# Two transformer blocks on one core: where the DVE takes its modulation tiles and value blocks in the first block's feed-forward net

## Chip, cores and metric

The kernel runs on one core of a Trainium2 chip. The metric is the device time of one execution in microseconds (us), as the median of several executions; an execution with the profiler on gives the trace. Engines are named as the profile names them: PE is TensorE (matrix products; PEld its weight loads), DVE is VectorE, ACT is ScalarE, POOL is GpSimd and SP is SyncE, which here only issues transfers from HBM.

## What is computed

The reference, in fp32, for 256 tokens of width 2048. Both blocks are modulated by six vectors, each a product of a 2048-vector with a 2048 x 2048 part of `w_mod` or `w_ada`:

```python
def first_block(x, c, ...):
    mod = silu(c) @ w_mod + b_mod                       # 2048 -> 6 x 2048
    sh_m, sc_m, g_m, sh_f, sc_f, g_f = split(mod, 6)
    h = rmsnorm(x, mix_pre_w) * (1 + sc_m) + sh_m
    x = x + g_m * rmsnorm(hybrid_mixer(h), mix_post_w)
    h = rmsnorm(x, ffn_pre_w) * (1 + sc_f) + sh_f
    u = causal_dwconv3(h @ w_up, ffn_conv_w)            # 2048 -> 2 x 5632, three taps over the tokens
    g, val = split(u, 2)
    y = (silu(g) * val) @ w_down                        # 5632 -> 2048
    return x + g_f * rmsnorm(y, ffn_post_w)

def second_block(x, c_2, ...):
    shift1, scale1, gate1, shift2, scale2, gate2 = split(silu(c_2) @ w_ada + b_ada, 6)
    h = rms_norm(x, norm1_w) * (1 + scale1) + shift1
    ...                                                 # pooling branch, attention branch, merge, w_o
    f = square(relu(h2 @ w_ff1)) @ w_ff2
    return x + gate2 * f
```

The change lies in the first block's `conv_ffn` (the "first net").

## The kernel before

**One weight load.** Every weight is fp32 and is used as a sum of two fp32r parts. SP brings 1 MB (128 x 2048) into one of four buffers `raw`. ACT rounds half of it, a *unit*, into `WH` (`round_unit`, L1097), DVE subtracts to get the rest into `WL` (`rest_unit`, L1516, called the *difference* here), and PE waits for that (`s_lo`) and multiplies by both parts. There are four `WH`/`WL` buffers, so ACT may round a unit when PE has finished the unit four before it.

**Slots.** The program is written out by hand as a list `SLOTS` with one weight load in each; every engine walks through the same list. In slot s, DVE does in this order: the two differences of the load that PE uses in slot s+1, the later work on jobs that ended in earlier slots (`results`, which calls `behind(n, lag)` for each job that ended `lag` slots ago, the largest lag first), and then the modulation tiles that the table `STREAM` puts there. ACT does the roundings and then its own `results`.

**The first net.** It begins with an opening part (`O_UP`, eight loads) beside the normalisation. Then `L_FFN` lists 132 loads: `w_up` for feature blocks f = 1 to 4 (32 loads), `w_down` group 0 (12), `w_up` f = 5 to 7 (24), `w_down` group 1 (12), `w_up` f = 8 to 10 (24), `w_down` group 2 (12), `w_down` group 3 (16). In `w_up` and in groups 0 to 2 the tokens are the rows of the result (`run_tokens`, L845 to L847; jobs `upt` and `downt`). An `upt` job has four loads of four 128-row blocks; a `downt` job has three loads of four, four and three blocks, so a group has 12 slots and 44 blocks. Each block is six matmuls of 512 columns.

**After an `upt` job.** DVE turns its result in 32 x 32 blocks from PSUM into `tmps` (view `TT`, L1629, lag 1). POOL then carries `tmps` with 16 small transfers into `UR` (L2094, `carry`), half 0 (`UF[0]`) for a gate job and half 1 (`UF[1]`) for a value job; this is counted by `s_tb`, 256 for each carry. Gate blocks (jobs below 11): ACT scales into `ug`, DVE adds two taps (`s_gc`), ACT does Silu. Value blocks (jobs from 11 up): at lag 5 to 8 ACT waits for the carry and scales one of four blocks into `uv` (L1205), DVE adds two taps and multiplies by `ug` (L1539, L1541, L1647; `s_up`); one slot later each, ACT rounds it into `FB` (L1200) and DVE takes the rest (L1553).

**After a `downt` job.** Group 0 is copied into `SUM1` by ACT, groups 1 and 2 are added by DVE (L1654, lag 1). In group 2, DVE also turns each finished sum into a buffer `TURNED1[f]` (L1659), and POOL carries it back. The buffers are used before, so DVE first waits until they are free: `TURNED1` is `tmps`, `UF[0]`, `UF[1]`, `ug`, and the first of them waits for the last carry out of `tmps` (`s_tb` at 256 x 20).

**Modulation tiles.** `mod` multiplies one 1 MB tile of `w_mod` or `w_ada` with the vector and sums (L1523, DVE). A tile takes a place in the same ring of four `raw` buffers. `spread(loads, mods)` mixes tiles evenly into a list of loads. 48 of them stand in the first net.

Of the kernel before, what the change touches and what calls it, by code (L numbers as in the profile page):

```python
# [253 lines left out]
def spread(loads, mods):  # L254
    out, at = [], 0
    for k, l in enumerate(loads):
        out.append(("load", l))
        while at < len(mods) and (at + 1) * len(loads) <= (k + 1) * len(mods):
            out.append(("mod",) + mods[at])
            at += 1  # L260
    return out
# [16 lines left out]
STREAM += spread(L_ALR + L_CONV[0:1], _mm1[0:3]) + spread(L_CONV[1:14], _mm1[3:15]) + spread(L_CONV[14:], _mm1[15:27])  # L278
STREAM += spread(L_R[0:7], _mm1[27:34])
STREAM += spread(L_R[7:], _mm1[34:35]) + spread(L_OUT[0:2], _mm1[35:36]) + spread(L_OUT[2:15], _mm1[36:48]) + spread(L_OUT[15:] + O_UP, [])  # L280
STREAM += spread(L_FFN[0:40], mod_tiles(0, 80)) + spread(L_FFN[40:48], [])
STREAM += spread(L_FFN[48:124], mod_tiles(1, 16, 0)) + spread(L_FFN[124:] + O_PROJ, [])
STREAM += spread(L_PROJ[0:7], []) + spread(L_PROJ[7:] + L_V2, _mm2[0:14])
STREAM += spread(L_AUP[0:10], []) + spread(L_AUP[10:], _mm2[14:16]) + spread(L_GA, _mm2[16:26])
STREAM += spread(L_GB + L_WO[0:12], _mm2[26:48]) + spread(L_WO[12:] + O_FF1, [])
# [42 lines left out]
def build(nc, A, out):  # L328
    with ExitStack() as ctx:
# [97 lines left out]
        TT = tmps[:, :, :].rearrange("p a t -> p (a t)")  # L427
        UF = [UR[:, half, :, :].rearrange("p a t -> p (a t)") for half in range(2)]
        SUM1 = [Y2[:, 4 * f:4 * f + 4, :].rearrange("p a t -> p (a t)") for f in range(4)]
        TURNED1 = [TT, UF[0], UF[1], ug[:, :, :].rearrange("p a t -> p (a t)")]  # L430
        y2 = Y2[:, :, :].rearrange("p a t -> p (a t)")
        uo = y2[:, 0:8 * (T + 2)].rearrange("p (j t) -> p j t", j=8)
        co = y2[:, 8 * (T + 2):8 * (T + 2) + 2 * T].rearrange("p (b t) -> p b t", b=2)
# [650 lines left out]
        def scalar():  # L1084
# [48 lines left out]
            def behind(n, lag):  # L1133
# [47 lines left out]
                elif j.kind == "upt" and j.i < 11 and 5 <= lag < 10:  # L1181
                    for q, part in ((lag - 6, "silu"), (lag - 5, "scale")):
                        i0 = 4 * (j.i - 1) + q
                        if part == "silu" and q >= 0:
                            S.wait_ge(s_gc, i0 + 1)
                            S.activation(ug[:, q, :], ug[:, q, :], ACT.Silu).then_inc(s_us, 1)
                        elif part == "scale" and q < 4:
                            S.wait_ge(s_tb, 256 * (2 * j.i - 1))
                            if i0 >= 4:
                                S.wait_ge(s_up, i0 - 3)  # L1190
                            S.activation(ug[:, q, :], UR[:, 0, q, :], ACT.Copy,
                                         scale=col("ffn_conv_w", 3 * (i0 + 4) + 2)).then_inc(s_gt, 1)
                elif j.kind == "upt" and j.i >= 11 and 5 <= lag < 10:
                    for q, part in ((lag - 6, "high"), (lag - 5, "scale")):
                        i0 = 4 * (j.i - 12) + q
                        if part == "high" and q >= 0:
                            S.wait_ge(s_up, i0 + 1)
                            if i0 + 4 >= 22:
                                S.wait_ge(s_unit, JOB_ENDS[DOWN_LAST[(i0 + 4) // 11 - 2]])
                            S.copy(FB[(i0 + 4) // 11 % 2][:, (i0 + 4) % 11, 0:T], uv[:, i0 % 2, :]).then_inc(s_fh, 1)  # L1200
                        elif part == "scale" and q < 4:
                            S.wait_ge(s_tb, 256 * (2 * j.i - 22))
                            if i0 >= 2:
                                S.wait_ge(s_f, i0 - 1)
                            S.activation(uv[:, i0 % 2, :], UR[:, 1, q, :], ACT.Copy,  # L1205
                                         scale=col("ffn_conv_w", 3 * (i0 + 48) + 2)).then_inc(s_vt, 1)
                elif j.kind == "downt" and j.g == 0 and lag == 1:
                    S.wait_ge(s_unit, JOB_ENDS[n])
                    S.copy(SUM1[j.i], PS[BY_TOKENS[n] % 2][:, :]).then_inc(s_da, 1)
                elif j.kind == "down" and j.g == 3 and lag == (2 if j.i < 14 else 1):  # L1210
                    wait_taken(S, n)
                    if j.i == 0:
                        S.wait_ge(s_eff, EFF_GATE_FFN)
                    elif j.i == 2:
                        load_logs()
                    y_squares(1, j.i, Y2[:, j.i, :], eff[:, 32 + j.i:33 + j.i])
                elif j.kind == "ga" and lag == 2 and j.i % 2:
                    wait_taken(S, n)
                    g = gt[:, j.i % 4 - 1:j.i % 4 + 1, :]
                    S.activation(g, g, ACT.Sigmoid).then_inc(s_gas, 1)  # L1220
                elif j.kind == "gb" and lag == 2:
                    wait_taken(S, n)
                    S.activation(gt[:, 0, :], gt[:, 0, :], ACT.Sigmoid).then_inc(s_gbs, 1)
                elif j.kind == "bup" and lag == 2:
                    S.wait_ge(s_mm, j.i + 1)
                    S.copy(MG[:, j.i, 0:T], M[:, j.i, :]).then_inc(s_mh, 1)
                elif j.kind == "wo" and lag == 1:
                    wait_taken(S, n)
                    if j.i >= 2:
                        S.wait_ge(s_yadd, 30 + j.i - 1)  # L1230
                    if j.i == 4:
                        load_logs()
                    S.activation(gt[:, j.i % 2, :], X[:, j.i, :], ACT.Square).then_inc(s_ysq, 1)
                elif j.kind == "ff1t" and lag == 1:
                    S.wait_ge(s_unit, JOB_ENDS[n])
                    if j.i == 3:
                        S.wait_ge(s_f2, 4)
                    else:
                        S.wait_ge(s_ft, j.i - 3)
                    S.activation(RELU, PS[BY_TOKENS[n] % 2][:, :], ACT.Relu).then_inc(s_ra, 1)  # L1240
                    S.wait_ge(s_ra, j.i - 2)
                    S.activation(RELU, RELU, ACT.Square).then_inc(s_rr, 1)
                elif j.kind == "ff1t" and lag == 6:
                    S.wait_ge(s_fb, 256 * (j.i - 2))
                    b = 4 * j.i % 16
                    S.copy(FC[j.g % 2][:, 0, b:b + 4, :], FD[j.g % 2][:, 1, b:b + 4, :]).then_inc(s_f2h, 4)
                elif j.kind == "ff2t" and j.g == 0 and lag == 1:
                    S.wait_ge(s_unit, JOB_ENDS[n])
                    if j.i < 2:
                        S.wait_ge(s_mod, MOD_COUNT[1, 95])  # L1250
                    elif j.i == 2:
                        S.wait_ge(s_f2o, 2)
                    S.copy(SUM[j.i], PS[BY_TOKENS[n] % 2][:, :]).then_inc(s_ta, 1)
                elif j.kind == "ff1" and lag == 2:
                    S.wait_ge(s_f2r, j.i - 7)
                    S.copy(FC[j.g % 2][:, 0, j.i % 16, :], gr[:, j.i % 3, :]).then_inc(s_f2h, 1)
# [110 lines left out]
                        S.activation(AB, AB, ACT.Exp).then_inc(s_hact, 1)  # L1367

            def results(s):
                for lag in (9, 8, 7, 6, 5, 4, 3, 2, 1):  # L1370
                    for n in DONE[s - lag]:
                        behind(n, lag)

# [131 lines left out]
        def vector():  # L1505
# [76 lines left out]
            def behind(n, lag):  # L1582
# [48 lines left out]
                elif j.kind == "upt" and j.i < 11 and 5 <= lag < 9:  # L1631
# [1 line left out]
                    i0 = 4 * (j.i - 1) + q  # L1633
                    V.wait_ge(s_gt, i0 + 1)
                    taps_from_0(ug[:, q, :], UR[:, 0, q, :], lambda c: col("ffn_conv_w", 3 * (i0 + 4) + c)).then_inc(s_gc, 1)
                elif j.kind == "upt" and j.i >= 11 and 5 <= lag < 10:
                    if lag > 5:
                        i0 = 4 * (j.i - 12) + lag - 6
                        V.wait_ge(s_fh, i0 + 1)
                        rest(FB[(i0 + 4) // 11 % 2][:, (i0 + 4) % 11, :], uv[:, i0 % 2, :]).then_inc(s_f, 1)  # L1640
                    if lag < 9:
                        q = lag - 5
                        i0 = 4 * (j.i - 12) + q
                        V.wait_ge(s_vt, i0 + 1)
                        step(taps_from_0(uv[:, i0 % 2, :], UR[:, 1, q, :], lambda c: col("ffn_conv_w", 3 * (i0 + 48) + c)))
                        V.wait_ge(s_us, i0 + 1)
                        V.tensor_tensor(uv[:, i0 % 2, :], uv[:, i0 % 2, :], ug[:, q, :], ALU.mult).then_inc(s_up, 1)  # L1647
                elif j.kind == "downt" and j.g and lag == 1:
# [5 lines left out]
                    V.tensor_tensor(total, total, PS[BY_TOKENS[n] % 2][:, :], ALU.add).then_inc(s_dv, 1)  # L1654
                    if j.g == 2:
                        V.wait_ge(s_dv, 4 + j.i + 1)
                        V.wait_ge(*((s_tb, 256 * 20), (s_gc, 40), (s_up, 40), (s_up, 40))[j.i])
                        for half in range(2):
                            ins = V.transpose(turned(TURNED1[j.i])[:, half, :, :, :], half_rows(total, half))  # L1659
                        ins.then_inc(s_dt, 1)  # L1660
# [259 lines left out]
                    heads(2 * (s - AT_NORM2 - 1) + half)  # L1920

            def results(s):
                for lag in (9, 8, 7, 6, 5, 4, 3, 2, 1):
                    for n in DONE[s - lag]:
                        behind(n, lag)

# [285 lines left out]
```

## Time and profile before

| | us |
|---|---|
| median of 3 executions (lowest, highest) | 2472.98 (2472.69, 2473.2) |
| the profiled execution, its own time | 2473.39 |
| its span in the trace | 2471.7 |
| PE busy | 2433.2 (98%) |
| DVE busy | 1908.5 (77%) |
| ACT busy | 1220.0 (49%) |
| POOL busy | 383.9 (16%) |

The granted clock of PE is full (1.0) throughout. Busy time alone says little here: PE's matmuls overlap in the profile (each 512-column one is shown with 0.39 us, and the next begins 0.23 us later), so the places that count are those where PE's row shows an idle time in front of a matmul, and what released it. A timeline row gives the start, the length, engine, line, operation and operands of an instruction (or of several alike in a row, xN), and in square brackets the engine's idle time before it and what ended that.

### The profile page before, as it was taken

How to read it: one execution, taken by the hardware profiler on the slowest of the kernel's cores; microseconds unless marked ns; L12 is line 12 of the kernel's file. 1: busy time of each engine (PE TensorE's matmuls, PEld its weight loads, DVE VectorE, ACT ScalarE, POOL GpSimd, SP SyncE). 2: the span in 40 equal slices, each digit the busy share in tenths (PEclk: the TensorE clock that was granted, in tenths of full speed). 3: DMA queues.
4: the chain of work that ended last, by engine and by line, in shares of the span. 5: the costliest groups of instructions: out<-in, count | busy, mean ns of one | idle time of the engine just before them, and what ended most of it. 6: DMA issues, size and time to landing. Idle time of an engine off the chain costs nothing.

```text
span 2471.7 us, 34060 instructions
## 1 busy us (share of the span) xinstructions
PE 2433.2 (98%) x13372; PEld 2107.6 (85%) x13376; DVE 1908.5 (77%) x2287; ACT 1220.0 (49%) x1592; POOL 383.9 (16%) x669
## 2 busy tenths in 40 slices
PE   7899999999999999999999999999999999999999
PEld 4699999988888888879988888888998888888887
DVE  6879999969976887889968688998777645545555
ACT  4354545545554544545545566554455544435433
POOL 0000000014412412443000000000003402203214
PEclk9999999999999999999999999999999999999999
DMA  9988898678987888988559677987679856656665
GB/s 382 408 349 307 325 357 325 221 256 291 293 285 256 296 295 293 293 269 289 187 197 330 230 288 259 325 320 289 205 250 342 286 200 207 209 199 207 209 206 162
DMA packets 242050, 673.43 MB, mean 272 GB/s; under 512 B 23345, under 2 KB 66353, under 8 KB 201697
## 3 DMA queue, kind: packets, MB, share of 16 engines
q1 hardware_dynamic: 219794, 645.06, 74.1%
q0 software_dynamic: 21664, 24.85, 3.8%
q8 instruction: 106, 1.74, 0.3%
q10 hardware_dynamic: 432, 1.35, 0.2%
q14 instruction: 54, 0.44, 0.1%
HBM read 647.58 MB, written 2.10 MB: 263 GB/s over the span
## 4 chain that ended last, share of the span: by engine, by line
PE 91%; DMA 4%; DVE 3%; issue 1%; ACT 1%; POOL 0%; SPq 0%; DVEq 0%; ACTq 0%
PE PS L845 15%; PE PS L847 15%; PE PS L846 15%; PE PM L707 12%; PE PM L710 6%; PE PM L694 5%; PE PM L695 5%; PE PM L696 5%; DMA raw<-in_w_mod 3%; PE PS L745 2%; PE PS L741 2%; PE PS L742 2%; DVE WL L1516 1%; PE PM L760 1%; PE PS L797 1%
## 5 line engine op out<-in xcount | busy, mean ns | idle before, releaser
L1516 DVE TENSOR_TENSOR WL<-raw,WH 128x1024 fp32r<-128x1024 f32 (+2 forms) x841 | 993.7, 1200 | 451.5 <-ACT WH L1097 449.9
L1097 ACT CAST WH<-raw 128x1024 fp32r<-128x1024 f32 (+2 forms) x841 | 859.4, 1032 | 901.7 <-PE PS L847 572.7
L1523 DVE CUSTOM_DVE_ANT_0 raw<-raw,cb 128x2048 f32<-128x2048 f32 x192 | 438.1, 2282 | 19.4 <-DMA raw<-in_w_mod 17.3
L845 PE MATMUL PS<-WH,H 128*128 128x512 f32 x992 | 386.1, 389 | 0.0
L847 PE MATMUL PS<-WH,H 128*128 128x512 f32 x992 | 385.9, 389 | 0.0
L846 PE MATMUL PS<-WL,H 128*128 128x512 f32 x992 | 385.9, 389 | 0.0
L2094 POOL DMA_DIRECT2D UR<-tmps x320 | 184.4, 584 | 702.0 <-DVE tmps L1629 674.2
L2094 POOL DMA_DIRECT2D FD<-TU x208 | 119.8, 584 | 953.5 <-DVE TU L1737 938.2
L707 PE MATMUL PM<-H,WH 128*128 128x512 f32 x832 | 262.4, 397 | 0.1
L845 PEld LDWEIGHTS PS<-WH,H 128*128 128x128 f32 x992 | 186.2, 188 | 38.8
L846 PEld LDWEIGHTS PS<-WL,H 128*128 128x128 f32 x992 | 186.2, 188 | 38.6
L847 PEld LDWEIGHTS PS<-WH,H 128*128 128x128 f32 x992 | 186.2, 188 | 38.6
L710 PEld LDWEIGHTS PM<-H,WL 128*128 128x128 f32 x832 | 156.3, 188 | 36.9
L845 PE MATMUL PS<-WH,FC 128*128 128x512 f32 x480 | 186.7, 389 | 0.0
L846 PE MATMUL PS<-WL,FC 128*128 128x512 f32 x480 | 186.7, 389 | 0.0
L847 PE MATMUL PS<-WH,FC 128*128 128x512 f32 x480 | 186.7, 389 | 0.0
L710 PE MATMUL PM<-H,WL 128*128 128x256 f32 x832 | 163.5, 278 | 0.0
L694 PE MATMUL PM<-H,WH 128*128 128x256 f32 (+1 forms) x528 | 150.5, 285 | 0.0
L695 PE MATMUL PM<-H,WH 128*128 128x256 f32 (+1 forms) x528 | 149.3, 283 | 0.0
L696 PE MATMUL PM<-H,WL 128*128 128x256 f32 (+1 forms) x528 | 149.3, 283 | 0.0
L707 PEld LDWEIGHTS PM<-H,WH 128*128 128x128 f32 x832 | 126.9, 189 | 0.6 <-issue 0.3
L845 PE MATMUL PS<-WH,FB 128*128 128x512 f32 x264 | 103.1, 390 | 4.1 <-DVE WL L1516 4.1
(384 smaller groups left out, 4176.4 us busy)
## 6 DMA issues: line engine op xcount, KB each, us to landing
raw<-in_w_ff SPq DMA_DIRECT2D x128, 1024.0 KB, 5.1
raw<-in_w_in SPq DMA_DIRECT2D x110, 1024.0 KB, 6.3
raw<-in_w_mod SPq DMA_DIRECT2D x96, 1024.0 KB, 7.0
raw<-in_w_ada SPq DMA_DIRECT2D x96, 1024.0 KB, 5.7
raw<-in_w_up SPq DMA_DIRECT2D x80, 1024.0 KB, 6.1
raw<-in_w_down SPq DMA_DIRECT2D x24, 1024.0 KB, 6.6
raw<-in_w_out SPq DMA_DIRECT2D x16, 1024.0 KB, 5.8
raw<-in_w_o SPq DMA_DIRECT2D x16, 1024.0 KB, 5.5
```

The costliest lines, as they stand in the source:

```text
L694: PE.matmul(acc(n), wh, rhs[:, 0:T], start=(kk == 0), stop=False)
L695: PE.matmul(acc(n), wh, rhs[:, T:2 * T], start=False, stop=False)
L696: return PE.matmul(acc(n), wl, rhs[:, 0:T], start=False, stop=ends)
L707: PE.matmul(both, WH[:, u % NUNIT, (t + q) * 128:(t + q + 1) * 128], rows, start=(kk == 0), stop=False)
L710: mm = PE.matmul(bank(n)[:, T:2 * T], WL[:, u % NUNIT, (t + q) * 128:(t + q + 1) * 128], moving[q], start=False, stop=(kk == JOBS[n].nk - 1))
L845: PE.matmul(b, hi, WH[:, u % NUNIT, w], start=(k + q == 0), stop=False)
L846: PE.matmul(b, hi, WL[:, u % NUNIT, w], start=False, stop=False)
L847: mm = PE.matmul(b, lo, WH[:, u % NUNIT, w], start=False, stop=(k + q == j.nk - 1))
L1097: S.copy(part(WH), w).then_inc(s_hi, 1)
L1516: V.tensor_tensor(part(WL), w, part(WH).bitcast(F32), ALU.subtract).then_inc(s_lo, 1)
L1523: V.tensor_tensor_reduce(w, w, cb[:, :], 1.0, 0.0, ALU.mult, ALU.add, mods[:, which, tile:tile + 1]).then_inc(s_mod, 1)
L2094: G.dma_start(dst[32 * a:32 * a + 32, :, b, :], turned_blocks(src)[32 * b:32 * b + 32, a, :, :]).then_inc(landed, 16)
```

## The change

Three things are done. First, `TURNED1` takes `UF[0]` for the first sum and `tmps` for the second, with the waits swapped. Second, every value block is handled one slot later (lags 6 to 10 where it was 5 to 9, on ACT and DVE), for which both `results` begin at lag 10. Third, the 48 modulation tiles of the first net are placed anew: before, 16 over the first 40 loads and 32 over loads 48 to 123; now 8 over `w_up` f = 1 to 4 and 8 over the first 8 loads of group 0, 6 over `w_up` f = 5 to 7, 11 over the 12 loads of group 1, 8 over `w_up` f = 8 to 10, 7 over group 2, and none in group 3. Nothing is added or removed: same matmuls, tiles, transfers and roundings.

```diff
-STREAM += spread(L_FFN[0:40], mod_tiles(0, 80)) + spread(L_FFN[40:48], [])
-STREAM += spread(L_FFN[48:124], mod_tiles(1, 16, 0)) + spread(L_FFN[124:] + O_PROJ, [])
+_mm80, _mm2a = mod_tiles(0, 80), mod_tiles(1, 16, 0)
+STREAM += spread(L_FFN[0:32], _mm80[0:8]) + spread(L_FFN[32:40], _mm80[8:]) + spread(L_FFN[40:48], [])
+STREAM += spread(L_FFN[48:68], _mm2a[0:6]) + spread(L_FFN[68:80], _mm2a[6:17]) + spread(L_FFN[80:104], _mm2a[17:25])
+STREAM += spread(L_FFN[104:116], _mm2a[25:]) + spread(L_FFN[116:] + O_PROJ, [])
...
-        TURNED1 = [TT, UF[0], UF[1], ug[:, :, :].rearrange("p a t -> p (a t)")]
+        TURNED1 = [UF[0], TT, UF[1], ug[:, :, :].rearrange("p a t -> p (a t)")]
...
-                elif j.kind == "upt" and j.i >= 11 and 5 <= lag < 10:
-                    for q, part in ((lag - 6, "high"), (lag - 5, "scale")):
+                elif j.kind == "upt" and j.i >= 11 and 6 <= lag < 11:
+                    for q, part in ((lag - 7, "high"), (lag - 6, "scale")):
...
-                elif j.kind == "upt" and j.i >= 11 and 5 <= lag < 10:
-                    if lag > 5:
-                        i0 = 4 * (j.i - 12) + lag - 6
+                elif j.kind == "upt" and j.i >= 11 and 6 <= lag < 11:
+                    if lag > 6:
+                        i0 = 4 * (j.i - 12) + lag - 7
...
-                        V.wait_ge(*((s_tb, 256 * 20), (s_gc, 40), (s_up, 40), (s_up, 40))[j.i])
+                        V.wait_ge(*((s_gc, 40), (s_tb, 256 * 20), (s_up, 40), (s_up, 40))[j.i])
...
-                for lag in (9, 8, 7, 6, 5, 4, 3, 2, 1):
+                for lag in (10, 9, 8, 7, 6, 5, 4, 3, 2, 1):
```

The order on DVE at two places. The line numbers of the changed kernel are two higher from L282 on. `WL` is the difference, `ISA` a modulation tile (two rows: the product and its sum), `uv` a value block, `ug` a gate block, `FB` the rest of a value block.

DVE in the middle of `w_down` group 1, from the first addition of a finished job (`Y<-Y,PS`) on, before:

```order
L1654 TENSOR_TENSOR Y<-Y,PS 128x1024
L1516 TENSOR_TENSOR WL<-raw,WH 128x1024
L1516 TENSOR_TENSOR WL<-raw,WH 128x512
L1539 SCALAR_TENSOR_TENSOR uv<-UR,cols,uv 128x255
L1541 SCALAR_TENSOR_TENSOR uv<-UR,cols,uv 128x254
L1647 TENSOR_TENSOR uv<-uv,ug 128x256
L1516 TENSOR_TENSOR WL<-raw,WH 128x1024 x2
L1553 TENSOR_TENSOR FB<-uv,FB 128x256
L1539 SCALAR_TENSOR_TENSOR uv<-UR,cols,uv 128x255
L1541 SCALAR_TENSOR_TENSOR uv<-UR,cols,uv 128x254
L1647 TENSOR_TENSOR uv<-uv,ug 128x256
L1523 ISA raw,mods<-raw,cb 128x2048
```

The same place, now:

```order
L1656 TENSOR_TENSOR Y<-Y,PS 128x1024
L1525 ISA raw,mods<-raw,cb 128x2048
L1525 ISA mods 128x1
L1518 TENSOR_TENSOR WL<-raw,WH 128x1024
L1518 TENSOR_TENSOR WL<-raw,WH 128x512
L1525 ISA raw,mods<-raw,cb 128x2048
L1525 ISA mods 128x1
L1518 TENSOR_TENSOR WL<-raw,WH 128x1024 x2
L1541 SCALAR_TENSOR_TENSOR uv<-UR,cols,uv 128x255
L1543 SCALAR_TENSOR_TENSOR uv<-UR,cols,uv 128x254
L1649 TENSOR_TENSOR uv<-uv,ug 128x256
L1525 ISA raw,mods<-raw,cb 128x2048
```

A tile now stands behind the work of each slot, ahead of the next slot's differences, and the first value block has moved behind one more pair of differences.

DVE at the first finished job of `w_down` group 2, before:

```order
L1516 TENSOR_TENSOR WL<-raw,WH 128x1024 x2
L1539 SCALAR_TENSOR_TENSOR ug<-UR,cols,ug 128x255
L1541 SCALAR_TENSOR_TENSOR ug<-UR,cols,ug 128x254
L1654 TENSOR_TENSOR Y<-Y,PS 128x1024
L1659 STREAM_TRANSPOSE tmps<-Y 128x4x4x32 x2
L1516 TENSOR_TENSOR WL<-raw,WH 128x1024
L1516 TENSOR_TENSOR WL<-raw,WH 128x512
L1539 SCALAR_TENSOR_TENSOR uv<-UR,cols,uv 128x255
L1541 SCALAR_TENSOR_TENSOR uv<-UR,cols,uv 128x254
L1647 TENSOR_TENSOR uv<-uv,ug 128x256
```

And now:

```order
L1518 TENSOR_TENSOR WL<-raw,WH 128x1024 x2
L1541 SCALAR_TENSOR_TENSOR ug<-UR,cols,ug 128x255
L1543 SCALAR_TENSOR_TENSOR ug<-UR,cols,ug 128x254
L1656 TENSOR_TENSOR Y<-Y,PS 128x1024
L1661 STREAM_TRANSPOSE UR<-Y 128x4x4x32 x2
L1518 TENSOR_TENSOR WL<-raw,WH 128x1024
L1518 TENSOR_TENSOR WL<-raw,WH 128x512
L1525 ISA raw,mods<-raw,cb 128x2048
L1525 ISA mods 128x1
L1518 TENSOR_TENSOR WL<-raw,WH 128x1024 x2
```

The first sum is turned into `UR` half 0, which the gate work just above it has finished reading, and the first value block of this place comes one slot later.

## Rows read from the trace of the kernel before

**Rows 1.** The page: busy times, chain that ended last, roundings (busy, mean ns | idle).

```profile
PE 2433.2 (98%) x13372; PEld 2107.6 (85%) x13376; DVE 1908.5 (77%) x2287; ACT 1220.0 (49%) x1592; POOL 383.9 (16%) x669
...
PE 91%; DMA 4%; DVE 3%; issue 1%; ACT 1%; POOL 0%; SPq 0%; DVEq 0%; ACTq 0%
...
L1097 ACT CAST WH<-raw 128x1024 fp32r<-128x1024 f32 (+2 forms) x841 | 859.4, 1032 | 901.7 <-PE PS L847 572.7
```

**Rows 2.** Waits of PE: line, released by, us in total, times, longest.

```profile
PE PS L845 <- DVE WL L1516: 4.1, 3, 2.2
```

**Rows 3.** Timeline of PE: first matmuls of groups, two waits in group 2, its end.

```profile
681.07 0.39 PE L845 MATMUL PS<-WH,FB 128*128 128x512 f32 x1
...
871.73 0.39 PE L845 MATMUL PS<-WH,FB 128*128 128x512 f32 x1
...
931.57 0.39 PE L845 MATMUL PS<-WH,H 128*128 128x512 f32 x1
...
1062.13 0.39 PE L845 MATMUL PS<-WH,FB 128*128 128x512 f32 x1
...
1090.34 0.50 PE L845 MATMUL PS<-WH,FB 128*128 128x512 f32 x1 [2.21 <-DVE WL L1516]
...
1095.75 0.47 PE L845 MATMUL PS<-WH,FB 128*128 128x512 f32 x1 [1.04 <-DVE WL L1516]
...
1126.88 0.28 PE L694 MATMUL PM<-FB,WH 128*128 128x256 f32 x1
```

**Rows 4.** Timeline of DVE at the first finished job of group 2.

```profile
1087.88 1.30 DVE L1659 STREAM_TRANSPOSE tmps<-Y 128x512 f32<-128x512 f32 x2 [4.87 <-DMA UR<-tmps]
1089.11 1.78 DVE L1516 TENSOR_TENSOR WL<-raw,WH 128x1024 fp32r<-128x1024 f32 x2
```

**Rows 5.** Timeline of ACT at the same place.

```profile
1087.81 0.51 ACT L1205 ACTIVATE uv<-UR,cols 128x256 f32<-128x256 f32 x1 [4.08 <-DMA UR<-tmps]
```

**Rows 6.** Timeline of POOL: within the last carry out of tmps.

```profile
1075.80 6.91 POOL L2094 DMA_DIRECT2D UR<-tmps  x12 [5.28 <-issue]
```

**Rows 7.** Timeline of DVE as group 0 begins (first row), and around group 1.

```profile
682.03 2.36 DVE L1516 TENSOR_TENSOR WL<-raw,WH 128x1024 fp32r<-128x1024 f32 x2
...
860.41 2.28 DVE L1523 CUSTOM_DVE_ANT_0 raw<-raw,cb 128x2048 f32<-128x2048 f32 x1
...
862.62 2.35 DVE L1516 TENSOR_TENSOR WL<-raw,WH 128x1024 fp32r<-128x1024 f32 x2
864.89 0.42 DVE L1553 TENSOR_TENSOR FB<-uv,FB 128x256 fp32r<-128x256 f32 x1
865.23 0.47 DVE L1539 SCALAR_TENSOR_TENSOR uv<-UR,cols,uv 128x255 f32<-128x255 f32 x1
...
866.60 2.35 DVE L1516 TENSOR_TENSOR WL<-raw,WH 128x1024 fp32r<-128x1024 f32 x2
...
878.87 1.82 DVE L1516 TENSOR_TENSOR WL<-raw,WH 128x1024 fp32r<-128x1024 f32 x2
...
890.48 0.48 DVE L1539 SCALAR_TENSOR_TENSOR ug<-UR,cols,ug 128x255 f32<-128x255 f32 x1
...
891.39 1.22 DVE L1654 TENSOR_TENSOR Y<-Y,PS 128x1024 f32<-128x1024 f32 x1
892.52 1.82 DVE L1516 TENSOR_TENSOR WL<-raw,WH 128x1024 fp32r<-128x1024 f32 x2
894.26 0.48 DVE L1539 SCALAR_TENSOR_TENSOR uv<-UR,cols,uv 128x255 f32<-128x255 f32 x1
```

**Rows 8.** Three stretches: us, busy of PE, PEld, DVE, ACT, POOL, PEclk, DMA share, GB/s.

```profile
871.70:931.50 59.80, 59.80 (x265) 49.53 (x264) 50.67 (x64) 29.67 (x41) 9.21 (x16) 1.00 0.86 290
...
395.00:450.00 55.00, 55.00 (x461) 55.00 (x460) 54.91 (x59) 29.17 (x50) 0.00 (x0) 1.00 0.98 362
50.00:130.00 80.00, 69.35 (x293) 53.83 (x294) 64.83 (x64) 28.80 (x53) 0.00 (x0) 1.00 1.03 409
```

**Rows 9.** Transfers issued in 860 to 940: count, KB each, median us to landing.

```profile
raw<-in_w_down SPq DMA_DIRECT2D x6, 1024.0 KB, 6.6
```

More of the change, by code:

```diff
@@ L1635, in behind @@
                     taps_from_0(ug[:, q, :], UR[:, 0, q, :], lambda c: col("ffn_conv_w", 3 * (i0 + 4) + c)).then_inc(s_gc, 1)
-                elif j.kind == "upt" and j.i >= 11 and 5 <= lag < 10:
-                    if lag > 5:
-                        i0 = 4 * (j.i - 12) + lag - 6
+                elif j.kind == "upt" and j.i >= 11 and 6 <= lag < 11:
+                    if lag > 6:
+                        i0 = 4 * (j.i - 12) + lag - 7
                         V.wait_ge(s_fh, i0 + 1)
                         rest(FB[(i0 + 4) // 11 % 2][:, (i0 + 4) % 11, :], uv[:, i0 % 2, :]).then_inc(s_f, 1)
-                    if lag < 9:
-                        q = lag - 5
+                    if lag < 10:
+                        q = lag - 6
                         i0 = 4 * (j.i - 12) + q
@@ L1922, in results @@
             def results(s):
-                for lag in (9, 8, 7, 6, 5, 4, 3, 2, 1):
+                for lag in (10, 9, 8, 7, 6, 5, 4, 3, 2, 1):
                     for n in DONE[s - lag]:
```

## The prediction

> **What bounds the kernel now.** I read the page first, for the share of each engine and the chain that ended last: PE is busy for 98% of the span and holds 91% of the chain, DVE is at 77% [rows 1]. So the time is PE's work plus the gaps in its row, and a change that adds no matmul counts only through those gaps. The view of who waits for whom gives the gaps in `run_tokens`: three, 4.1 us together, the longest 2.2 us, each ended by a difference on DVE [rows 2]. PE's timeline puts them into `w_down` group 2 [rows 3]; nowhere else in the first net's `w_up` jobs or groups 0 to 2 does PE wait.
>
> What they really cost is read from the first matmuls. Group 1, which runs without a gap, takes 931.57 - 871.73 = 59.84 us for its 44 blocks, 1.36 us a block; group 2 has the same matmuls and takes 1126.88 - 1062.13 = 64.75 us [rows 3]. The gaps are worth **4.9 us**.
>
> Their cause is on three more timelines. DVE wants to turn the first finished sum into `tmps`, and waits 4.87 us for the last carry to have read it [rows 4]. ACT waits 4.08 us for the same carry, with its first value block [rows 5]. The carry is late since POOL stopped for 5.28 us ahead of the last 12 of its 16 transfers [rows 6]. Behind DVE's wait stand the differences, and PE starts 1.23 us after the first of them begins (1089.11 to 1090.34) [rows 3, 4].
>
> **The prices.** DVE runs back to back where I take them [rows 7], so a price is the distance from one start to the next: two differences 2.27 us (862.62 to 864.89), those of a three-block load 1.74 (892.52 to 894.26), the rest of a value block 0.34 and the value block itself 1.37 (864.89 to 865.23 to 866.60), a gate block 0.91 and an addition 1.13 (890.48 to 891.39 to 892.52), a tile 2.21 (860.41 to 862.62). Turning a sum takes 1.23 (1087.88 to 1089.11) [rows 4]. On PE a step of four blocks is 5.44 us, of three 4.08. I call the slots of a group steps 0 to 11; in step i DVE prepares the differences of step i+1 first, so PE enters step i+1 no earlier than 1.23 us after DVE began step i. The prices fit the known gaps: from 1089.11, the differences, a value block and a tile (1.74 + 1.37 + 2.21) and 1.23 give 1095.7; PE restarted at 1095.75 [rows 3].
>
> **Part one, the swapped buffers with the later value blocks: -4.9 us.** The first sum now waits for the gate blocks, which DVE has done just ahead of it. ACT comes to its first value block one four-block step later: it had arrived at 1087.81 - 4.08 = 1083.73 [rows 5], now at about 1089.2, and the carry landed by 1087.8. It starts some 0.7 us later now (one value block more, 1.37, stands ahead of the last turning, less a tile's delay), so it lands near 1088.5: nothing waits. The second sum needs the same carry three steps later still. Either edit alone would leave the other engine's wait in place; together they remove it.
>
> **Part two, the value blocks' new place in the `w_up` jobs: 0.** The fullest step now has two differences, a rest, a value block, a gate block and a turning, 2.27 + 0.34 + 1.37 + 0.91 + 1.23 = 6.1 us for PE's 5.44, but once in eight steps, and the steps around it have 3 to 4 us. That cover is DVE's idle time there.
>
> **Part three, the tiles.** What leaves the `w_up` jobs and group 3 returns nothing, as PE has no gap there. What arrives in the groups is the point of this forecast.
>
> *Group 1*, 11 tiles in steps 0 to 10, before 5. Step 0 ended on DVE at 878.87, 7.14 us after PE's first matmul of the group [rows 3, 7]; it gets one value block more, so 8.5. Steps 1 to 9 now hold the differences of six four-block and three three-block loads (18.8), three gate blocks (2.7), four value blocks (5.5), five rests (1.7), three additions (3.4) and nine tiles (19.9): 52.0 us. With 1.23, PE can enter step 11 at 8.5 + 52.0 + 1.2 = 61.7; undisturbed it would at 59.84 - 4.08 = 55.8. **+6.0 us.** With the four tiles of before the same sum stays under 51, which is why that group shows no gap.
>
> *Group 0*, 8 tiles in slots 96 to 103 (its steps 0 to 6 and the step ahead), where 3 stood in its first 7 steps. DVE began step 0 at 682.03, 0.96 us after PE's first matmul [rows 3, 7]; one more tile stands two steps ahead, of which about 1.1 us is not absorbed by idle time. Step 0 is then 2.27 + 0.34 + 1.37 + 0.91 + 1.23 + 2.21 = 8.3, ending at 10.4. Steps 1 to 6 hold four four-block and two three-block loads' differences (12.6), three gate blocks, two value blocks and two rests (6.2) and six tiles (13.3): 32.0. With 1.2 that is 43.6, and PE would enter step 8 after 30 blocks, at 40.8: **+2.8 us**. Then the tiles end and DVE catches up.
>
> *Group 2*, 7 tiles. Step 0 ends at 8.5 as in group 1; steps 1 to 9 hold 18.8 + 2.7 + 5.5 + 1.7 as there, three additions with turnings (7.4) and five tiles (11.1): 47.2. With 1.2 that is 56.9 against 55.8: **+1.2 us**.
>
> *Transfers.* A tile takes one of the four `raw` buffers, so with a tile in each step a load is asked for only two steps ahead, when an earlier load's differences are done. No row shows this ring with a tile beside each `w_down` load. A load lands 6.6 us after its issue [rows 9]; with a rounding of 1.03 us [rows 1] and a difference of 1.14 that is 8.8 us, under the 10 us of two steps: lower bound 0. For the upper one, the stretch 395 to 450, which also has a tile for each load, moved 362 GB/s [rows 8]: group 1's eleven loads and eleven tiles (22.3 MB) would take 61.6 us for PE's 55.8, group 0's seven and seven (14.2 MB) 39.1 for 35.4. If that came on top of DVE's overrun and not beside it, it is 9.5 us. The two run beside each other, so I take 1.0, near the lower end.
>
> The Trainium skill's page "DMA: Bandwidth & Descriptors", section Specifications, puts the HBM limit of one core at about 358 GB/s; the trace does not hold to it, since 50 to 130 ran at 409 GB/s [rows 8]. By the page's figure group 1's 22.3 MB would need 62.3 us, an estimate, some 6.5 over PE's time.
>
> **Sum.** -4.9 + 6.0 + 2.8 + 1.2 + 1.0 = +6.1 us on the profiled execution's 2473.4; that one lies 0.4 above the median, so **2479.1**. The bounds of the transfers alone make it 2478.1 to 2487.6. About 0.2% (4.95 us) is what a measurement of this kernel can tell from no change, so the lines are 2468.0 and 2477.9.
>
> **Rivals.** *A, the overrun never reaches PE.* It decides at DVE's sum: group 1 stays free of gaps if steps 1 to 9 take under 46 us where I have 52. For it: in 395 to 450 DVE is busy 54.91 of 55 us and PE has no gap [rows 8]. Against it: PE's step there is as long as DVE's work, while here DVE is asked for more than PE's time, and the prices met the known restarts to 0.1 us. Then only part one is left: 2473.0 - 4.9 = 2468.1, on the line between faster and no change; 0.20 (0.08 below the line).
>
> *B, the overrun is half of what I add up,* because PE's lead is larger than the one load that I allow (ACT rounds ahead by two units): 0.5 x 10.0 - 4.9 = +0.1, up to +4.9 where less is saved: 2473 to 2477.9; 0.12.
>
> *C, the transfers set the pace.* The ring of four and the rate of the stretch 395 to 450 come in series with DVE's delay, since a late difference asks for the next load late. For it: that rate is under what 22.3 MB in 55.8 us asks (400 GB/s). Against it: the 409 GB/s of 50 to 130 on the same queue [rows 8]. 2482 to 2487.6; 0.13. By the Trainium skill's figure above it would come to this.
>
> *D, the change doesn't do what it says:* the carry lands later than the value blocks' new slot, and part one returns nothing: +11.0, 2484; 0.02.
>
> **Numbers.** The forecast, 2477.5 to 2482, has 0.53, of which 0.06 lie under the line. Slower by over 0.2%: 0.47 + 0.13 + 0.02 = 0.62; within: 0.06 + 0.12 + 0.12 = 0.30; faster: 0.08. The range for 8 in 10 leaves out the larger part of A below and the end of C above: 2470 to 2487.
>
> **What would show it.** Right: PE's waits for `WL` in `run_tokens` come in steps 5 to 11 of group 1 (about 6 us) and steps 2 to 8 of group 0 (2.8), small ones late in group 2, none at its first sum; DVE has no idle time in steps 1 to 9 of group 1, and group 1 takes about 66 us from first matmul to first matmul, group 2 about 61. Wrong: a group 1 of 59.84 us (A), or ACT's roundings there released by `raw` transfers and DVE idle behind them (C), or the turning's wait for `UR<-tmps` still there (D).

## The result, and the profile after

The changed kernel takes 2486.95 us (median of 4 runs, 2486.19 to 2488.41), the kernel before 2472.84 beside it: ratio 1.0058, 95% interval 1.0041 to 1.0076, slower by 14.1 us. A second set of 4 runs, later, gave 2485.91 against 2473.56: 1.0050 (1.0035 to 1.0065), slower by 12.4. The forecast was +6.1: the sign is right, the time lies at the very end of the range (2470 to 2487), and the size is off by a factor of two.

First the page of the changed kernel (span; busy times; the chain that ended last) and then its view of waits between 600 and 1180 us (us in total, times, longest), which answer to [rows 1, 2]:

```profile
span 2485.4 us, 34064 instructions
...
PE 2439.0 (98%) x13376; PEld 2107.7 (85%) x13376; DVE 1910.3 (77%) x2287; ACT 1217.9 (49%) x1592; POOL 383.0 (15%) x669
...
PE 87%; DVE 6%; DMA 5%; issue 1%; ACT 1%; SPq 0%; DVEq 0%; ACTq 0%
```
```profile
ACT WH L1099 <- DMA raw<-in_w_down: 69.7, 23, 5.1
...
PE PS L847 <- DVE WL L1518: 12.2, 14, 2.0
```

In the kernel before, the same view has for ACT:

```profile
ACT WH L1097 <- DMA raw<-in_w_down: 8.4, 4, 3.5
```

Busy shares say nothing of it: DVE is at 77% before and after. PE's share of the chain fell from 91% to 87%, and its three gaps of 4.1 us became fourteen of 12.2 us, each still ended by a difference on DVE. ACT's waits for `w_down` loads, 8.4 us before and 69.7 now, are shown because the prediction named them as the sign of its rival C.

The gaps lie in the three `w_down` groups. PE's timeline has the first matmuls of group 0 and of what follows it, then the same of groups 1 and 2, which answer to [rows 3]:

```profile
681.04 0.39 PE L847 MATMUL PS<-WH,FB 128*128 128x512 f32 x1
...
747.64 0.39 PE L847 MATMUL PS<-WH,H 128*128 128x512 f32 x1
...
878.20 0.39 PE L847 MATMUL PS<-WH,FB 128*128 128x512 f32 x1
...
946.54 0.47 PE L847 MATMUL PS<-WH,H 128*128 128x512 f32 x1 [0.27 <-DVE WL L1518]
...
1077.19 0.39 PE L847 MATMUL PS<-WH,FB 128*128 128x512 f32 x1
...
1140.44 0.28 PE L696 MATMUL PM<-FB,WH 128*128 128x256 f32 x1
```

So the groups take 66.60, 68.34 and 63.25 us, where 59.84 is the time without a gap. The `w_up` jobs between them are unchanged (747.64 to 878.20 is 130.56; before, 741.17 to 871.73, the same). The excess is 6.8 + 8.5 + 3.4 = 18.7 us; the 4.9 us that group 2 had before have to be taken off. It is more than the 12.2 us of the view: each of the 14 gaps costs some 0.26 us more than listed (the view counts from the shown end of the matmul before, 0.39 - 0.23 = 0.16 us after the next could have begun, and the matmul behind the gap is followed some 0.1 us late), and 1.7 us are the granted clock's (e10). That makes some 17.5 of the 18.7 us; the last 1.2 us are not accounted for.

DVE alone doesn't explain that. Two steps of group 1 on the timelines of ACT and DVE show the second cause:

```profile
908.52 1.99 ACT L1099 CAST WH<-raw 128x1024 fp32r<-128x1024 f32 x2 [4.73 <-DMA raw<-in_w_down]
909.60 2.36 DVE L1518 TENSOR_TENSOR WL<-raw,WH 128x1024 fp32r<-128x1024 f32 x2 [1.41 <-ACT WH L1099]
...
913.25 2.28 DVE L1525 CUSTOM_DVE_ANT_0 raw<-raw,cb 128x2048 f32<-128x2048 f32 x1
913.76 2.00 ACT L1099 CAST WH<-raw 128x1024 fp32r<-128x1024 f32 x2 [2.84 <-DMA raw<-in_w_down]
915.46 2.35 DVE L1518 TENSOR_TENSOR WL<-raw,WH 128x1024 fp32r<-128x1024 f32 x2
```

A load lands so late that ACT has stood idle for 4.73 us; DVE, which the tile table leaves no time to spare here, has come to the end of its own work and stands idle for the last 1.41 us of it and of the rounding. At the next load ACT waits too (2.84 us), but DVE still has a tile to do and loses nothing. So what a late load costs here is what is left of its lateness when DVE has come to the end of its own work. The chain of waits through the worst place, in group 0 (start, us, what):

```profile
702.06 2.28 DVE WL L1518 x2
704.35 0.02 issue
704.36 9.15 DMA raw<-in_w_down
...
713.54 1.06 ACT WH L1099
...
714.62 1.24 DVE WL L1518
...
715.99 0.47 PE PS L847
```

The differences that end at 704.35 free a `raw` buffer, the load is asked for then, and it is in flight for 9.15 us. The prediction had used 6.6 [rows 9].

### The profile page after: what moved, and what is told of

It is laid out like the page before. It is cut to its first block, busy times and chain, and to the rows that moved or that the text cites. A ratio compares the mean times of both kernels' runs of the same rounds, so it can differ in the third digit from the quotient of the medians.

```text
span 2485.4 us, 34064 instructions
## 1 busy us (share of the span) xinstructions
PE 2439.0 (98%) x13376; PEld 2107.7 (85%) x13376; DVE 1910.3 (77%) x2287; ACT 1217.9 (49%) x1592; POOL 383.0 (15%) x669
## 4 chain that ended last, share of the span: by engine, by line
PE 87%; DVE 6%; DMA 5%; issue 1%; ACT 1%; SPq 0%; DVEq 0%; ACTq 0%
PE PS L847 14%; PE PS L848 14%; PE PS L849 14%; PE PM L709 12%; PE PM L712 6%; PE PM L696 5%; PE PM L697 5%; PE PM L698 5%; DMA raw<-in_w_mod 3%; DVE WL L1518 2%; PE PS L747 2%; PE PS L743 2%; PE PS L744 2%; DVE raw L1525 2%; DMA raw<-in_w_down 1%
```

## The experiments

The theory after the result: DVE's overrun is as large as forecast, and the transfers' lateness comes on top of it, in series, because both hang on one ring of four buffers. The rivals: DVE's work is larger than added up; the transfers alone set the pace; or something else of the new table costs the time. All times are medians; the intervals are of the ratio to the kernel before. PE's timeline gave the lengths of the groups for each kernel (us, from first matmul to first matmul):

| kernel | group 0 | group 1 | group 2 | time |
|---|---|---|---|---|
| before | 60.10 | 59.84 | 64.75 | 2473.5 |
| e1, parts one and two | 59.84 | 59.84 | 59.84 | 2468.46 |
| e2, tile table alone | 65.63 | 67.01 | 64.33 | 2486.74 |
| e3, tiles cheap on DVE | 62.12 | 64.36 | 60.41 | 2476.22 |
| e4, tiles cheap to load | 62.78 | 66.04 | 61.18 | 2478.48 |
| e5, swap alone | 59.83 | 59.83 | 62.95 | 2471.33 |
| e6, later blocks alone | 59.84 | 59.84 | 64.83 | 2473.71 |
| e7, tiles at half the bytes | 64.42 | 66.54 | 61.16 | 2480.60 |
| e8, fewer tiles in groups | 59.84 | 61.60 | 60.49 | 2470.99 |
| e9, cheap in both ways | 59.84 | 59.84 | 59.84 | 2467.98 |
| after | 66.60 | 68.34 | 63.25 | 2486.95 |
| e10, after again | 66.12 | 68.09 | 63.00 | 2485.91 |

**e1: the change without its tile table.**

```diff
-_mm80, _mm2a = mod_tiles(0, 80), mod_tiles(1, 16, 0)
-STREAM += spread(L_FFN[0:32], _mm80[0:8]) + ...
+STREAM += spread(L_FFN[0:40], mod_tiles(0, 80)) + spread(L_FFN[40:48], [])
+STREAM += spread(L_FFN[48:124], mod_tiles(1, 16, 0)) + spread(L_FFN[124:] + O_PROJ, [])
```

> The change without its third part: swapped buffers and value blocks one slot later, the tiles placed as before. Theory (the new places of the tiles cost everything, parts one and two return the 4.9 us of gaps in group 2): about 2468, groups 0, 1 and 2 each 60 us from first matmul to first matmul, no wait for UR<-tmps on DVE's turning. Rival V (the later slot of the value blocks itself loads DVE so much that PE waits): 2473 or more, with gaps in group 1 or in the w_up jobs.

Measured 2468.46, ratio 0.9980 (0.9971 to 0.9989), 5.1 under the kernel before. Its windows of groups 1 and 2 have PE busy throughout (us, PE, PEld, DVE, ACT, POOL, PEclk, DMA share, GB/s):

```profile
871.70:931.50 59.80, 59.80 (x266) 49.51 (x265) 52.23 (x68) 30.38 (x43) 9.20 (x16) 1.00 0.85 287
1062.00:1122.00 60.00, 60.00 (x267) 49.71 (x266) 57.56 (x77) 29.66 (x43) 36.00 (x63) 1.00 0.93 293
```

Parts one and two are the whole gain; it is the fastest of the full kernels, ahead of both that were compared.

**e2: the tile table alone** (buffers and value blocks as before).

```diff
-        TURNED1 = [UF[0], TT, UF[1], ug[:, :, :].rearrange("p a t -> p (a t)")]
+        TURNED1 = [TT, UF[0], UF[1], ug[:, :, :].rearrange("p a t -> p (a t)")]
...
-                elif j.kind == "upt" and j.i >= 11 and 6 <= lag < 11:
+                elif j.kind == "upt" and j.i >= 11 and 5 <= lag < 10:
```

> The third part alone: tiles in their new places, buffers and value blocks as before. Theory: groups 0 and 1 are stretched as in the changed kernel (66.6 and 68.3 us), and group 2 keeps its 4.9 us of gaps or more: 2489 to 2494. Rival V: groups 0 and 1 stay near 60 us, 2475 or less.

Measured 2486.74, ratio 1.0056 (1.0041 to 1.0072): below what was expected, and the same as the whole change. With the tiles in the groups, parts one and two return nothing that shows in the time. The view of waits for group 2 shows why that gain shrank there:

```profile
DVE tmps L1661 <- DMA UR<-tmps: 2.2, 1, 2.2
```

DVE comes to the turning so late that it waits 2.2 us for the carry and not 4.87 [rows 4]: the carry's delay and the tiles' delay overlap there. Group 2 is 1.1 us longer than in the changed kernel, groups 0 and 1 are 1.0 and 1.3 us shorter. In group 0 the changed kernel loses 1.7 us to its granted clock (e10), which did not fall in this trace; why group 1 is shorter is not shown. The trace is of the fastest of four executions, which lie between 2485.18 and 2489.22.

**e3 and e4: the two costs of a tile, one at a time.** In e3 the 26 tiles in the groups are loaded whole and reduced over a sixteenth; in e4 a sixteenth is loaded and the whole buffer reduced.

```diff
+IN_GROUPS = set(_mm80[8:] + _mm2a[6:17] + _mm2a[25:])
...
-                V.tensor_tensor_reduce(w, w, cb[:, :], 1.0, 0.0, ALU.mult, ALU.add,
+                c = 128 if (which, tile) in IN_GROUPS else 2048
+                V.tensor_tensor_reduce(w[:, 0:c], w[:, 0:c], cb[:, 0:c], 1.0, 0.0, ALU.mult, ALU.add,
```
```diff
-                    SP.dma_start(raw_of(slot), A[...][x[2]]).then_inc(s_raw[slot], 16)
+                    c = 128 if x[1:] in IN_GROUPS else 2048
+                    SP.dma_start(raw_of(slot)[:, 0:c], A[...][x[2]][:, 0:c]).then_inc(s_raw[slot], 16)
```

> The changed kernel, but DVE takes only the first 128 of 2048 columns of the 26 tiles that stand in groups 0, 1 and 2 (the modulation vectors are incomplete there); their transfers and their places in the ring of four stay. DVE-sum theory, as forecast (DVE's work in a group exceeds PE's): the gaps go, groups 0, 1, 2 at 60 us, 2468. Transfer theory (a tile in each step brings more than the queue delivers, whatever DVE does): groups 0 and 1 stay above 63 us, 2475 to 2485. If both are needed in series (a late difference asks late for the next load): between, nearer to 2470, since a load is then asked for some 2 us sooner in each step.

> The changed kernel, but the transfers of the 26 tiles in groups 0, 1 and 2 bring only 128 of 2048 columns (the rest of the buffer holds an earlier load, so these modulation vectors are wrong); DVE does all of its work on them. DVE-sum theory with my prices: groups 0, 1, 2 at 62.8, 65.8 and 61 us, about 2478. Transfer theory: loads land in about 5 us, ACT waits no more for w_down, groups at 60 us, 2468.

Measured: e3 2476.22, 1.0011 (1.0002 to 1.0020); e4 2478.48, 1.0021 (1.0012 to 1.0030). Over e1 that is 7.8 us for the transfers alone and 10.0 for DVE alone; the changed kernel has 18.5 and, in its second set, 17.5. e4's groups came out at the DVE sums (62.8, 65.8 and 61 expected). e3 lies in the range of the transfer theory and well above the "nearer to 2470" that was expected of two costs in series, though its group 0 stays under that theory's 63 us: with DVE out of the way, the transfers alone cost more than the theory after the result had them at. The chain through group 1, shares by line, is another in each. First e3, then e4, then the changed kernel:

```profile
by line: DMA raw<-in_w_down 40.3%; DVE WL L1519 15.7%; DMA raw<-in_w_up 11.5%; ACT WH L1100 8.1%; PE PS L850 6.3%; PE PS L849 5.9%; PE PS L848 5.9%; issue 2.2%; DVE Y L1658 1.9%; DVE uv L1545 0.8%; DVE uv L1543 0.6%; DVE FB L1557 0.5%; DVE 
```
```profile
by line: DVE WL L1520 32.7%; DVE raw L1527 31.9%; issue 7.4%; DVE Y L1658 5.6%; DVE uv L1545 3.8%; DVE uv L1543 3.1%; DVE FB L1557 2.7%; DVE ug L1543 2.5%; PE PS L849 2.2%; DVE tmps L1633 2.0%; PE PS L850 1.8%; PE PS L851 1.7%; ACT WH L1101
```
```profile
by line: DVE WL L1518 28.9%; DVE raw L1525 21.2%; DMA raw<-in_w_down 12.9%; DMA raw<-in_w_up 10.4%; issue 6.0%; ACT WH L1099 4.7%; DVE uv L1543 3.6%; DVE uv L1541 3.0%; DVE FB L1555 2.5%; DVE tmps L1631 1.9%; DVE ug L1541 1.8%; DVE Y L1656 
```

With transfers alone the chain goes through loads, with DVE alone through differences and tiles, and in the changed kernel through both in turn. The windows of group 1 in the same order (e3, e4, changed) say it in DVE's column, the third of the busy times in a row (behind the window's length, PE and PEld):

```profile
873.70:938.00 64.30, 60.52 (x265) 49.13 (x264) 43.59 (x80) 28.28 (x42) 9.19 (x16) 1.00 0.98 346
```
```profile
874.70:940.70 66.00, 61.79 (x265) 48.98 (x264) 64.89 (x80) 29.08 (x43) 9.20 (x16) 1.00 0.59 186
```
```profile
878.20:946.50 68.30, 62.28 (x265) 48.75 (x263) 64.99 (x80) 28.39 (x42) 9.19 (x16) 1.00 0.91 322
```

DVE has the same 65 us of work in e4 and in the changed kernel, and is idle for 1.1 us of the group in the one and for 3.3 in the other; the 2.2 us more are the 2.3 by which the group grew. The rival of larger DVE work falls with that. The one of transfers alone falls with e4, which still costs 10.0 us with a sixteenth of the tiles' bytes.

**e5 and e6: part one's two halves, each alone.** e5 has only the swap of `UF[0]` and `TT` and of their waits, e6 only the later value blocks (the two other parts of the diff undone).

```diff
-        TURNED1 = [TT, UF[0], UF[1], ...]
+        TURNED1 = [UF[0], TT, UF[1], ...]
```
```diff
-                elif j.kind == "upt" and j.i >= 11 and 5 <= lag < 10:
+                elif j.kind == "upt" and j.i >= 11 and 6 <= lag < 11:
```

> Only the swapped buffers, value blocks and tiles as before. Theory (two engines wait for the same late carry, and each wait alone holds PE): ACT still waits until about 1087.8 with its roundings behind it, so PE keeps its first gap in group 2 (about 2.4 us) and loses the two later ones: 2470 to 2471. Rival (DVE's wait was the only one that counted): all 4.9 us come back, 2468.

> Only the value blocks one slot later, buffers and tiles as before. Theory: DVE's turning of the first sum still waits for the carry, to about 1088.6, PE has one gap in group 2 of about 3 us: 2471 to 2472. Rival (ACT's wait was the one that counted): 2468.

Measured: e5 2471.33, 0.9992 (0.9983 to 1.0001); e6 2473.71, 1.0000 (0.9991 to 1.0009). In e5 ACT's wait for the carry stays and passes to DVE; in e6 DVE's wait for it stays. The rows of the two timelines:

```profile
1088.04 0.51 ACT L1205 ACTIVATE uv<-UR,cols 128x256 f32<-128x256 f32 x1 [4.71 <-DMA UR<-tmps]
1088.58 0.48 DVE L1539 SCALAR_TENSOR_TENSOR uv<-UR,cols,uv 128x255 f32<-128x255 f32 x1 [2.92 <-ACT uv L1205]
```
```profile
1088.61 1.31 DVE L1659 STREAM_TRANSPOSE tmps<-Y 128x512 f32<-128x512 f32 x2 [5.75 <-DMA UR<-tmps]
...
1091.07 0.50 PE L845 MATMUL PS<-WH,FB 128*128 128x512 f32 x1 [3.10 <-DVE WL L1516]
```

e5 came out near what was expected (2470 to 2471), with two gaps in group 2, 2.6 us together, in place of one of 2.4: the swap alone returns 2.2 us. e6 has the one gap that was expected and yet gains nothing. Its windows of this stretch show where the rest is: after the 3.10 us gap the granted clock is at half for part of the next 4 us.

```profile
1085.00:1092.00 7.00, 3.90 (x18) 2.91 (x17) 3.39 (x5) 2.51 (x3) 1.79 (x4) 1.00 0.49 131
1092.00:1096.00 4.00, 4.00 (x13) 3.13 (x12) 4.00 (x4) 0.23 (x1) 4.00 (x8) 0.58 0.94 262
```

That is (1 - 0.58) x 4 = 1.7 us, the size of the miss (2473.71 for 2471 to 2472).

**e7: half the bytes.** e4's edit with 1024 in place of 128: a queue limited by bytes should give nearly all of the transfers' cost back, a ring whose cost goes with the landing time about half.

> The changed kernel, but the transfers of the 26 tiles in groups 0, 1 and 2 bring 1024 of 2048 columns (these modulation vectors are wrong); DVE does all of its work on them. It asks what makes DVE's overrun and the transfers add up. Theory Q (the rate: the transfers cost only since 22 MB in group 1 fill the queue, and 16.5 MB do not): about as with 128 columns, 2478 to 2480. Theory R (the ring: each tile holds a buffer and a turn in the queue, so the cost goes with its landing time): halfway, 2481 to 2484.

Measured 2480.60, 1.0028 (1.0018 to 1.0039): 2.1 over e4, where the whole tiles are 7.4 to 8.5 over it. It lies between the two ranges, nearer to Q's. Halving the bytes took away some three quarters. In groups 1 and 2 that is 1.8 of 2.3 us and all of 2.1, so there it is mainly the bytes in flight. Group 0 kept 1.6 of its 3.8 us, and as 1.7 of the 3.8 are the granted clock (e10), which did not fall in this run, most of what the transfers cost there stayed: for group 0 theory Q is not shown.

**e8: fewer tiles in the groups,** 5, 8 and 6 in place of 8, 11 and 7, the rest in the `w_up` jobs.

```diff
-STREAM += spread(L_FFN[0:32], _mm80[0:8]) + spread(L_FFN[32:40], _mm80[8:]) + ...
+STREAM += spread(L_FFN[0:32], _mm80[0:11]) + spread(L_FFN[32:40], _mm80[11:]) + ...
-STREAM += spread(L_FFN[48:68], _mm2a[0:6]) + spread(L_FFN[68:80], _mm2a[6:17]) + ...
+STREAM += spread(L_FFN[48:68], _mm2a[0:8]) + spread(L_FFN[68:80], _mm2a[8:16]) + ...
```

> The changed kernel with 5, 8 and 6 tiles in groups 0, 1 and 2 where it has 8, 11 and 7; the others stand in the w_up jobs (11, 8, 10), none in group 3. By the forecast's prices steps 1 to 9 of group 1 are 52.0 - 3 x 2.21 = 45.4 us, PE's step 11 is met at 8.5 + 45.4 + 1.2 = 55.1 for 55.8: no gap from DVE; the eleven steps bring 19.1 MB, 343 GB/s. Theory: groups at 60 us, 2468 to 2469. Rival (any tile beside a w_down load costs its share, with no threshold): about three quarters of the changed kernel's loss in group 1 stay, 2476 to 2480.

Measured 2470.99, 0.9991 (0.9982 to 1.0000). Seven of 26 tiles less in the groups take away 16 of the 18.5 us, so the cost does not go with the number of tiles, and the rival (2476 to 2480) falls. The time is still 2 to 3 us over what was expected. PE's waits in 600 to 1180 are down to two:

```profile
ACT WH L1099 <- DMA raw<-in_w_down: 41.6, 20, 4.8
...
PE PS L847 <- DVE WL L1518: 1.4, 2, 1.3
```

ACT still waits 41.6 us for loads, and it hardly reaches PE: DVE's work in group 1, 64.99 us in the changed kernel, is down to 59.25, just under PE's 59.84. What it lost against e1 (2.5 us) is in groups 1 and 2.

**e9: both costs away,** e3's and e4's edits together.

> The changed kernel, with the 26 tiles in groups 0 to 2 cut in both ways at once: transfer and reduction take 128 of their 2048 columns (so those 26 products are left out but for a sixteenth). S (two causes in series: DVE's time and the transfers' time add up, and nothing else in the tile table costs anything): all three groups 59.8 us, as with the old table, and 2468.5, about 5 under the kernel before. O (something else of the new table costs, such as the places of the tiles' issues in SP's queue or of their sums): groups 0 and 1 stay 1 to 2 us over 59.84, and the time is 2470 to 2472.

Measured 2467.98, 0.9977 (0.9967 to 0.9987), all groups at 59.84: S. Nothing else of the table costs time. And in the time the two causes add up: e3 + e4 - e9 is 2476.22 + 2478.48 - 2467.98 = 2486.7, where the changed kernel has 2486.95 and 2485.91. That it fits to 1 us is partly chance. By group, 1 is 2.2 us under the sum (8.5 for 4.5 and 6.2) and 0 and 2 are 1.5 over, and in group 0 that excess is the granted clock's 1.7 us (e10), which neither e3 nor e4 lost. Without the clock, the changed kernel's groups are 17.0 and, in e10, 16.0 us over 59.84 each; e4's are 10.5 over, e3's 7.4. So the two costs together are far more than the larger, and a little less than their sum.

**e10: the changed kernel again.**

> The changed kernel unaltered, for its group 0 and its granted clock. K (the fall of the clock belongs to the stretch of short gaps in group 0): group 0 again about 66.6 us from first matmul to first matmul, with matmuls 0.43 us apart for 2 to 3 us near 717 to 720. V (it came by chance in one execution): group 0 without it, about 65 us, as the 65.6 with the tile table alone; groups 1 and 2 within 0.5 us of 68.3 and 63.3 in both. Time 2486 to 2488.

Measured 2485.91, and group 0 again at 66.12: the fall of the clock came again in the same place, as K has it, and not by chance in one execution. The windows behind the gap before 716 us, first in the changed kernel's first profile, then in this one:

```profile
716.00:717.00 1.00, 1.00 (x4) 0.82 (x5) 1.00 (x2) 0.00 (x0) 0.00 (x0) 0.84 1.15 444
717.00:718.00 1.00, 1.00 (x4) 0.80 (x3) 0.93 (x3) 0.00 (x0) 0.00 (x0) 0.50 1.01 418
718.00:719.00 1.00, 1.00 (x4) 0.71 (x3) 1.00 (x2) 0.26 (x1) 0.00 (x0) 0.50 0.88 358
719.00:720.00 1.00, 1.00 (x4) 0.81 (x3) 1.00 (x1) 1.00 (x2) 0.00 (x0) 0.50 0.79 250
720.00:721.00 1.00, 1.00 (x6) 0.82 (x5) 1.00 (x3) 1.00 (x3) 0.00 (x0) 0.95 1.04 380
```
```profile
717.00:718.00 1.00, 1.00 (x4) 0.71 (x4) 0.95 (x3) 0.00 (x0) 0.00 (x0) 0.50 1.02 422
```

Adding up 1 minus the granted clock over the five windows gives 0.16 + 1.5 + 0.05 = 1.7 us, in both executions. Group 0 is 1.5 and 1.1 us over e3 and e4 together.

## Why the prediction was right in sign and wrong in size

- **Part one, -4.9: right, taken for itself.** e1 gained 5.1. "Either edit alone would leave the other engine's wait in place; together they remove it" is what e5 and e6 show. In e1 ACT's first value block stands at 1088.99 with no wait ahead of it; the working had "about 1089.2". The swap alone already returns 2.2 us (e5). What the forecast left out is that this gain does not add to the tiles' cost in whatever order one takes them: set on top of the tile table it gave nothing (e2).
- **Part two, 0: right.** The `w_up` jobs between the groups kept their length in every kernel (130.55 to 130.68 us).
- **DVE's term, +10.0: right, group by group.** The sums were +2.8, +6.0 and +1.2; e4, where only DVE is loaded, has +2.94, +6.20 and +1.34, and its time is 10.0 over e1. Group 2 hides a slip: three additions with turnings are 3 x (1.13 + 1.23) = 7.1 us and not 7.4, so the prices give +0.9 there. Rivals A and B fall with e4.
- **The transfers, 1.0: the step that failed.** "The two run beside each other, so I take 1.0, near the lower end." For the most part they run one behind the other. The term measures 7.4 to 8.5 (changed kernel less e4, time; by the groups 7.2 to 8.2). Of that, 1.7 us are the granted clock's in group 0, for which the forecast had no term. The upper bound, "if that came on top of DVE's overrun and not beside it, it is 9.5 us", was the right case, and its total is near; its parts are not. It had 3.7 us in group 0, 5.8 in group 1 and nothing in group 2. On top of DVE's overrun the transfers cost 3.8 (2.1 without the clock), 2.3 and 2.1 us; alone, in e3, they cost 2.3, 4.5 and 0.6.
- **Why the lower bound did not hold.** It set 6.6 + 1.03 + 1.14 = 8.8 us against "the 10 us of two steps". Both sides were off. The 6.6 is a median, and it is the longest landing that counts: the late load of group 0 took 9.15. In group 1 the median of the `w_down` loads did not move. First the kernel before, in 872 to 931, then the changed kernel, in 878 to 947:

```profile
DMA to landing us min/median/max: 4.4/6.3/7.8
```
```profile
DMA to landing us min/median/max: 4.7/6.3/8.8
```

The 8.8 us are those of the load that ACT waited 4.73 us for in the rows of group 1 above. And the two steps are DVE's: it was back for this load at 714.62 - 1.42 = 713.2, 8.85 us after the load was issued. Landing and the first rounding took 10.2, and the rest was idle time of an engine that had no time in hand. A load of 6.6 us would have been in time. The 1.42 is the idle time in this row of DVE's timeline:

```profile
714.62 2.36 DVE L1518 TENSOR_TENSOR WL<-raw,WH 128x1024 fp32r<-128x1024 f32 x2 [1.42 <-ACT WH L1099]
```

- **Rival C** had the place and the sign ("ACT's roundings there released by `raw` transfers and DVE idle behind them") and its 2482 to 2487.6 holds the time. It got 0.13 because 50 to 130 had run at 409 GB/s [rows 8]. In e3's group 1 the DMA engines moved 346 GB/s and were 98% busy; in 50 to 130 their busy share is 1.03 at 409 GB/s. Why they moved more there was not tried. The Trainium skill's page "DMA: Bandwidth & Descriptors", section Specifications, gives about 358 GB/s of HBM bandwidth for one core, half of a stack's 716. The stretch 50 to 130 is over that, and so the 346 GB/s being within 4% of it does not show that e3 met this limit.

With e1's 5.1 and the two costs as they measure alone, e4's 10.0 and e3's 7.8, the sum is -5.1 + 10.0 + 7.8 = +12.7; measured were +12.4 and +14.1. It is this near by some chance, as the groups of e9's paragraph show.

## What to carry to other kernels

Where two resources are each within a few per cent of a stage's time and hang on one short ring of buffers, don't take the larger overrun: here the sum was nearer (16 to 17 us for 10.5 and 7.4), though by stage it was only a rough guide. An engine with no time in hand turns a late arrival into lost time, and asks late for the next. A median landing time is no price there: in group 1 it stayed at 6.3 us, and the longest landing rose from 7.8 to 8.8. Time in hand is what hides lateness, so streamed extra work belongs in the stages that have it, here the `w_up` jobs, and a few pieces too many in one stage can cost nearly all (e8: 7 of 26 tiles were 16 of 18.5 us).

## What the runs showed of the hardware

The granted clock fell after gaps in PE's row of only 2 to 3 us. It fell to half (matmuls 0.43 us apart, not 0.23) after one gap of 3.10 us in e6, and in group 0 of the changed kernel after a gap of 2.0 us in the first trace and of 2.08 in e10's; it cost about 1.7 us each time, nearly as much again as such a gap. It did not fall in group 2 of the kernel before, where the longest gap is 2.21 us [rows 3], nor in e2, where the gap in the same place of group 0 is longer than the changed kernel's, 2.58 us. PE's rows of that gap and of the one ahead of it, in the changed kernel, in e10 and in e2:

```profile
709.58 0.50 PE L847 MATMUL PS<-WH,FB 128*128 128x512 f32 x1 [0.47 <-DVE WL L1518]
...
715.99 0.47 PE L847 MATMUL PS<-WH,FB 128*128 128x512 f32 x1 [2.00 <-DVE WL L1518]
```
```profile
698.00 0.47 PE L847 MATMUL PS<-WH,FB 128*128 128x512 f32 x1 [0.92 <-DVE WL L1518]
...
715.60 0.47 PE L847 MATMUL PS<-WH,FB 128*128 128x512 f32 x1 [2.08 <-DVE WL L1518]
```
```profile
702.58 0.50 PE L847 MATMUL PS<-WH,FB 128*128 128x512 f32 x1 [0.78 <-DVE WL L1518]
...
715.02 0.47 PE L847 MATMUL PS<-WH,FB 128*128 128x512 f32 x1 [2.58 <-DVE WL L1518]
```

Neither the length of the gap nor a shorter one close ahead of it tells the falls from the rest: in e10 the gap ahead is 17.6 us away. The two windows behind e2's gap:

```profile
716.00:717.00 1.00, 1.00 (x6) 0.82 (x5) 0.96 (x4) 0.15 (x1) 0.00 (x0) 1.00 1.04 426
717.00:718.00 1.00, 1.00 (x6) 0.84 (x5) 0.96 (x3) 1.00 (x2) 0.00 (x0) 1.00 0.92 389
```

What sets these apart is open. Whether a fifth `raw` buffer would take the two causes apart again was not tried either.
